# Shared ScalarE tables, the first two MLP units interleaved, the last squares summed on TensorE, and small moves between engines in a one-core block kernel

## The edit

One table set that holds both Ln and Exp is loaded by hand ahead of the norms, after each stage that needs another one (Silu, Sin, Gelu). The first two units of the MLP are computed block by block together. In the groups 0 (after `wout`) and 5 (the last norm) the square of the last block isn't added by GpSimd: TensorE sums it as a second accumulating product, in group 0 in bank 5. The copy of the rotary key into the 8 heads moves from GpSimd to ScalarE. In each layer VectorE takes the queries ahead of two remainders (`blo` 6, 7) that no product needs before `wo`. The last scaling of all 8 output blocks is on VectorE.

```diff
+LN_EXP = "natural_log_exp_and_others"
+        direct = {0: ring["x", 0, KB - 1], 5: ring["x", 5, KB - 1]}
+        def adds(n):
+            return n - (n > direct[0])
+        def sum_bank(g):
+            return bank[5 if g == 0 else 7]
...
             def group_sum(g, acc, bk):
-                pe.wait_ge(sq_added, ring["y" if g == 1 else "x", g, KB - 1] + 1)
-                return pe.matmul(bk[:, :], const("ones"), acc[:, :], start=True, stop=True)
+                if g not in direct:
+                    pe.wait_ge(sq_added, adds(ring["y" if g == 1 else "x", g, KB - 1] + 1))
+                    return pe.matmul(bk[:, :], const("ones"), acc[:, :], start=True, stop=True)
+                n = direct[g]
+                pe.wait_ge(sq_added, adds(n))
+                pe.matmul(bk[:, :], const("ones"), acc[:, :], start=True, stop=False)
+                pe.wait_ge(xsq_ready, n + 1)
+                return pe.matmul(bk[:, :], const("ones"), sqr[n % 2][:, :], start=False, stop=True)
...
+            def first_two(job, o):
+                for k in range(2):
+                    pe.wait_ge(lo_ready, job.u0 + k + 1)
+                    pe.wait_ge(taken, taken_0 + o + k - 1)
+                for s in blocks:
+                    pe.wait_ge(a_lo, a_lo_0 + s + 1)
+                    c = slice(s * P, (s + 1) * P)
+                    for k in range(2):
+                        x = (job.u0 + k) % 2
+                        mm = passes(bank[(o + k) % 2][:, :], whi[x][:, c], wlo[x][:, c], blk(ahi, s), blk(alo, s), s == 0, s == KB - 1)
+                        if s == KB - 1:
+                            mm.then_inc(unit_done, 1)
             for j, (up, down) in enumerate(mlp_jobs()):
-                for b in range(KB):
-                    unit(up.u0 + b, ..., (lambda s: (a_lo, a_lo_0 + s + 1)) if j + b == 0 else None)
+                if j == 0:
+                    first_two(up, first_out[up.name])
+                for b in range(0 if j else 2, KB):
+                    unit(up.u0 + b, first_out[up.name] + b, ahi, alo, blocks)
...  (scalar: the same line at seven places: after the first Silu, before the latent scan, after the
...   gates' Silu, after Sin, after the Gelu of v, after the Gelu of u, in the last job of the FFN)
+            act.preload_act_table_set(LN_EXP)
...  (scalar, after the vts copies, before the split of uk)
+                act.wait_ge(kr_ready, kr_ready_0 + l + 1)
+                act.wait_ge(unit_done, JOB[f"uk{l}"].u0)
+                act.activation(kh[0:64, :].rearrange("p (h t) -> p h t", h=MH),
+                               tt[0][0:64, :].unsqueeze(1).broadcast_to((64, MH, LAT)), ACT.Identity).then_inc(kr_copied, 1)
...  (vector)
                 split(JOB[f"uv{l}"].u0)
-                for b in range(2):
-                    dve.wait_ge(mix_hi, mix_hi_0 + 8 * l + b + 1)
-                    dve.tensor_tensor(blk(blo, 6 + b), rt[b][:, :], blk(bhi, 6 + b).bitcast(F32), ALU.subtract).then_inc(mix_lo, 1)
                 query_taken(0)
                 query_taken(1)
                 split(JOB[f"uq{l}"].u0)
                 maxima(0)
                 maxima(1)
+                for b in range(2):
+                    ...   (the same two remainders)
...
-            for b in range(5):
+            for b in range(KB):
                 dve.tensor_tensor(blk(pf, b), blk(pf, b), rsx[:, :], ALU.mult).then_inc(fin_dve, 1)
...  (gpsimd)
-                for b in range(1, KB):
+                for b in range(1, KB - 1 if g in direct else KB):
                     add(("x", g, b), accx)
...
-                pool.wait_ge(kr_ready, kr_ready_0 + l + 1)
                 pool.wait_ge(unit_done, JOB[f"uk{l}"].u0)
-                pool.tensor_copy(kh[0:64, :]..., tt[0][0:64, :]...).then_inc(kr_copied, 1)
...
-            for b in range(5, KB):
-                pool.tensor_tensor(blk(pf, b), blk(pf, b), rsx[:, :], ALU.mult).then_inc(fin_pool, 1)
```

More of the change, by code:

```diff
@@ L891, in _ @@
             for b in range(KB):
[L892 to L895, removed]
+                sp_.wait_ge(fin_dve, fin_dve_0 + b + 2)
                 sp_.dma_start(out[b * P:(b + 1) * P, :], blk(pf, b)).then_inc(out_stored, 16)
@@ L1425, in _ @@
                     head_sum(2 * k + 1)
-            group_sum(0, accx, bank[7]).then_inc(gsum_full, 1)
+            group_sum(0, accx, sum_bank(0)).then_inc(gsum_full, 1)
             blocks = range(KB)
+            def first_two(job, o):
[10 more added lines that the diff above has]
+                            mm.then_inc(unit_done, 1)
             for j, (up, down) in enumerate(mlp_jobs()):
-                for b in range(KB):
-                    unit(up.u0 + b, first_out[up.name] + b, ahi, alo, blocks, (lambda s: (a_lo, a_lo_0 + s + 1)) if j + b == 0 else None)
+                if j == 0:
+                    first_two(up, first_out[up.name])
+                for b in range(0 if j else 2, KB):
+                    unit(up.u0 + b, first_out[up.name] + b, ahi, alo, blocks)
                 for b in range(KB):
@@ L1444, in _ @@
                     elif i == 6:
-                        pe.wait_ge(sq_added, ring["c", l, 4] + 1)
+                        pe.wait_ge(sq_added, adds(ring["c", l, 4] + 1))
                         pe.wait_ge(grs_ready, g + 1)
@@ L1528, in scores @@
                     if m == 2:
-                        pe.wait_ge(mix_lo, mix_lo_0 + 8 * l + 1)
+                        pe.wait_ge(mix_t, mix_t_0 + 2 * l + 1)
                     elif m > 2:
@@ L1568, in _ @@
                     if m == 0:
-                        pe.wait_ge(mix_lo, mix_lo_0 + 8 * l + 2)
+                        pe.wait_ge(mix_t, mix_t_0 + 2 * l + 2)
                         pe.wait_ge(uv_taken, l + 1)
@@ L1930, in square @@
                 if n >= 2:
-                    act.wait_ge(sq_added, n - 1)
+                    act.wait_ge(sq_added, adds(n - 1))
                 act.activation(sqr[n % 2][:, :], src, ACT.Square, scale=scale).then_inc(xsq_ready, 1)
@@ L1950, in group_rs @@
                 act.wait_ge(gsum_full, gsum_full_0 + g + 1)
-                act.activation(lnb[:, :], bank[7][:, :], ACT.Ln, bias=EPS, scale=1.0 / D).then_inc(gln, 1)
+                act.activation(lnb[:, :], sum_bank(g)[:, :], ACT.Ln, bias=EPS, scale=1.0 / D).then_inc(gln, 1)
                 act.wait_ge(gln, g + 1)
@@ L2043, in _ @@
                         act.activation(vsq[b][:, :], blk(pf, i), ACT.Square).then_inc(v_sq, 1)
+                        if b == 1:
+                            act.preload_act_table_set(LN_EXP)
                     elif i == 8:
@@ L2062, in _ @@
                         act.activation(blk(pf, i), blk(pf, i), ACT.Gelu_apprx_tanh).then_inc(u_gelu, 1)
+                        if i == 11:
+                            act.preload_act_table_set(LN_EXP)
                 for b in range(2):
@@ L2131, in _ @@
                         if j == 2:
+                            if b == 0:
+                                act.preload_act_table_set(LN_EXP)
                             stream_block(dn.name, b)
@@ L2789, in _ @@
                     dve.tensor_tensor(rt[b][:, :], rt[b][:, :], blk(pf, 10 + b), ALU.mult).then_inc(mix_t, 1)
-                split(JOB[f"uv{l}"].u0)
-                for b in range(2):
-                    dve.wait_ge(mix_hi, mix_hi_0 + 8 * l + b + 1)
-                    dve.tensor_tensor(blk(blo, 6 + b), rt[b][:, :], blk(bhi, 6 + b).bitcast(F32), ALU.subtract).then_inc(mix_lo, 1)
                 def query_taken(h):
@@ L2799, in query_taken @@
                     dve.tensor_tensor(blk(qh, h), query_bank(h)[:, :], ropeq[:, :], ALU.mult).then_inc(taken, 1)
+                split(JOB[f"uv{l}"].u0)
                 query_taken(0)
@@ L2813, in _ @@
                 maxima(1)
+                for b in range(2):
+                    dve.wait_ge(mix_hi, mix_hi_0 + 8 * l + b + 1)
+                    dve.tensor_tensor(blk(blo, 6 + b), rt[b][:, :], blk(bhi, 6 + b).bitcast(F32), ALU.subtract).then_inc(mix_lo, 1)
                 for m in range(n_att):
@@ L2906, in add @@
                 if n:
-                    pool.wait_ge(sq_added, n)
+                    pool.wait_ge(sq_added, adds(n))
                 pool.tensor_tensor(acc[:, :], acc[:, :], sqr[n % 2][:, :], ALU.add).then_inc(sq_added, 1)
             def group(g):
-                for b in range(1, KB):
+                for b in range(1, KB - 1 if g in direct else KB):
                     add(("x", g, b), accx)
@@ L2934, in _ @@
                     add(("c", l, i), accq if i < 3 else acckv)
-                pool.wait_ge(kr_ready, kr_ready_0 + l + 1)
                 pool.wait_ge(unit_done, JOB[f"uk{l}"].u0)
-                pool.tensor_copy(kh[0:64, :].rearrange("p (h t) -> p h t", h=MH),
-                                 tt[0][0:64, :].unsqueeze(1).broadcast_to((64, MH, LAT))).then_inc(kr_copied, 1)
                 if l == 0:
@@ L2953, in _ @@
             group(5)
-            pool.wait_ge(fin_dve, fin_dve_0 + 1)
-            pool.wait_ge(grs_ready, 6)
```

(2 more changed lines are left out.)

## The computation

```python
def rmsnorm(x, g):
    y = x * lax.rsqrt(jnp.mean(x * x, axis=-1, keepdims=True) + EPS)
    return y * g

# first block, after the token mixers (y_lat: ssd half and 8 normed, gated heads)
x = x + g1 * (y_lat @ w_out)
x = x + g2 * jnp.square(jax.nn.relu(modulate(rmsnorm(x, norm2_g), sh2, sc2) @ w1)) @ w2
x = rmsnorm(x, final_g)
# second block
for l in range(2):
    h = rmsnorm(x, mix_norm[l])
    p = h @ w_in[l]                                   # 384 | 256 | 32 | 256 | 512
    a = mla_mixer(p[..., :384], p[..., 384:640], p[..., 640:672], ...)
        # q = rmsnorm(.) @ w_uq, k and v = rmsnorm(.) @ w_ukv, 8 heads, the rotary key
        # (32 wide) is the same for all heads; softmax; o = p @ v
    b = pool_mixer(p[..., 672:928], w_pool[l], pool_scale[l])      # windowed means
    c = sg_mixer(p[..., 928:], sg_norm[l], w_s[l], b_s[l])         # gelu, norm, mix over 128 tokens
    x = x + jnp.concatenate([a, b, c], -1) @ w_o[l]
    h = rmsnorm(x, ffn_norm[l])
    x = x + (silu(h @ w_gate[l]) * (h @ w_up[l])) @ w_down[l]
x = rmsnorm(x, final_norm)
```

## Where the time went without the edit

| what | value |
|---|---|
| time, median of 3 runs | 2407.49 us |
| profiled execution, its own time | 2413.18 us |
| span of its trace | 2411.4 us |
| TensorE busy | 2274.1 us (94%) |
| VectorE, ScalarE, GpSimd busy | 1344.9, 976.4, 182.2 us |
| mean granted TensorE clock | 0.98 |
| granted clock, 853 to 859 us (start of the MLP) | 0.50 |
| granted clock, 1280 to 1284 us (before the key product) | 0.50 |
| granted clock, 1296 to 1300 us (key product) | 0.57 |

### One profiled run, no edit

The page is one execution under the profiler, slowest core; times in us unless marked ns, Lnnn a source line. Parts: engine busy times, 40 slices in busy tenths (PEclk is TensorE's granted clock), DMA queues, the critical chain, the costliest instruction groups (busy, mean ns, idle before and its releaser), DMA issues.

```text
span 2411.4 us, 31110 instructions
## 1 busy us (share of the span) xinstructions
PE 2274.1 (94%) x12442; PEld 1821.8 (76%) x12442; DVE 1344.9 (56%) x2090; ACT 976.4 (40%) x1593; POOL 182.2 (8%) x157
## 2 busy tenths in 40 slices
PE   3999999988998989999998999999999899999997
PEld 2798886755886768888876578888887558888885
DVE  8677777686775355443455644344454654434445
ACT  3555554444329342332444643222245454222222
POOL 0000000000100100000213020000011302000002
PEclk9999999998999989999999999999999999999998
DMA  6344426532544222222321022233232102322222
GB/s 261 105 131 132 175 79 199 172 100 70 163 147 160 96 81 96 97 97 95 101 91 53 27 65 94 98 99 99 97 104 79 53 18 81 103 96 96 96 94 81
DMA packets 117104, 252.27 MB, mean 105 GB/s; under 512 B 45088, under 2 KB 49952, under 8 KB 116192
## 3 DMA queue, kind: packets, MB, share of 16 engines
q1 hardware_dynamic: 102672, 215.14, 27.3%
q0 software_dynamic: 5136, 18.88, 2.4%
q10 hardware_dynamic: 9152, 16.26, 2.0%
HBM read 225.07 MB, written 25.17 MB: 104 GB/s over the span
## 4 chain that ended last, share of the span: by engine, by line
PE 84%; DVE 6%; ACT 5%; issue 2%; DMA 1%; SPq 1%; POOL 0%; ACTq 0%; DVEq 0%
PE bank L1371 19%; PE bank L1372 19%; PE bank L1373 19%; PE bank L987 8%; PE bank L986 3%; PE bank L1532 2%; PE bank L1252 2%; PE bank L1545 1%; DMA modw<-in_w_mod 1%; PE bank L1082 1%; PE bank L1084 1%; PE bank L1083 1%; PE bank L1289 1%; DVE wlo L2559 1%; PE bank L1574 1%
## 5 line engine op out<-in xcount | busy, mean ns | idle before, releaser
L1872 ACT ACTIVATE whi<-raw 128x1024 fp32r<-128x1024 f32 (+1 forms) x268 | 278.6, 1041 | 902.5 <-PE bank L1373 898.0
L1371 PE MATMUL bank<-ahi,whi 128*128 128x512 f32 x1152 | 454.4, 394 | 9.0 <-DVE alo L2673 6.0
L1372 PE MATMUL bank<-alo,whi 128*128 128x512 f32 x1152 | 450.7, 391 | 0.0
L1373 PE MATMUL bank<-ahi,wlo 128*128 128x512 f32 x1152 | 450.5, 391 | 0.0
L2559 DVE TENSOR_TENSOR wlo<-raw,whi 128x1024 fp32r<-128x1024 f32 (+1 forms) x268 | 328.4, 1226 | 131.6 <-ACT whi L1872 131.2
L1371 PE MATMUL bank<-bhi,whi 128*128 128x512 f32 x736 | 286.5, 389 | 0.0
L1372 PE MATMUL bank<-blo,whi 128*128 128x512 f32 x736 | 286.3, 389 | 0.0
L1373 PE MATMUL bank<-bhi,wlo 128*128 128x512 f32 x736 | 286.3, 389 | 0.0
L1371 PEld LDWEIGHTS bank<-ahi,whi 128*128 128x128 f32 x1152 | 217.6, 189 | 60.3 <-issue 11.4
L1372 PEld LDWEIGHTS bank<-alo,whi 128*128 128x128 f32 x1152 | 217.6, 189 | 46.0 <-issue 1.4
L1373 PEld LDWEIGHTS bank<-ahi,wlo 128*128 128x128 f32 x1152 | 217.6, 189 | 45.6
(11 more groups left out here) (437 smaller groups left out, 3658.2 us busy)
## 6 DMA issues: line engine op xcount, KB each, us to landing
raw<-in_s_gu SPq DMA_DIRECT2D x88, 512.0 KB, 3.3
raw<-in_s_qkvx SPq DMA_DIRECT2D x34, 512.0 KB, 3.9
late_modw<-in_w_mod POOLq DMA_DIRECT2D x32, 512.0 KB, 3.9
raw<-in_s_up SPq DMA_DIRECT2D x32, 512.0 KB, 3.3
raw<-in_s_down SPq DMA_DIRECT2D x32, 512.0 KB, 3.2
raw<-in_s_dn SPq DMA_DIRECT2D x32, 512.0 KB, 3.3
raw<-in_s_win SPq DMA_DIRECT2D x24, 512.0 KB, 3.3
raw<-in_s_zg SPq DMA_DIRECT2D x16, 512.0 KB, 3.5
```

Of the source, the lines that this page charges most:

```text
L1371: pe.matmul(out, w_hi, x_hi, start=start, stop=False)
L1372: pe.matmul(out, w_hi, x_lo, start=False, stop=False)
L1373: return pe.matmul(out, w_lo, x_hi, start=False, stop=stop)
L1872: act.activation(whi[u % 2][:, 0:width[u + 2] * P], raw[u % 2][:, 0:width[u + 2] * P], ACT.Identity).then_inc(hi_ready, 1)
```

## On the chip

Faster: a run takes 1.3% less time than it did.

The changed kernel takes 2376.15 us (median of 4 runs, 2373.70 to 2377.22) against 2408.53 us of the kernel before beside it (2404.82 to 2409.74): a ratio of 0.9867, 95% interval 0.9850 to 0.9884, or 32.4 us less. Its trace has a span of 2371.9 us.

The account below looks back on a forecast made before the run. TensorE is busy 94% of the span, so only its waits and slow stretches can be won. Terms 12 + 3 + 4 + 4.5 + 0.5 + 1 + 4.5, some 29, 28 taken: 2379.5 us, 8 in 10 between 2370 and 2390.

Parts of the forecast that it names:

- Norms before the key product: Table loads ahead of the key product: TensorE's wait vanishes in both layers (7.9 us), 4 us of half clock return; 12 us.
- Norm before the first input product: Table loads in front of the first input product: their removal clears TensorE's 3.0 us wait there.
- Head norms: TensorE's waits for head squares: about 4 of 7.7 us go; TensorE soon bounds the stage, the new load costs 1.3.
- Rotary key: Key copy moved to ScalarE: waits for keys shrink 1.2 us a layer, plus 2 us of clock in all; 4.5 together.
- Queries first: Queries ahead of two remainders in each layer: the wait only moves, as the same VectorE work precedes the softmax; 0 to 1 us.
- Start of the MLP: First MLP units: norm ready 4 us earlier, but half clock and unit 2's 3.6 us split wait; net 1 to 2 us.
- Tail: End of the kernel: GpSimd's add (1.27) and a load (1.28) go, products overlap (1.1), scaling loses contention (0.8); 4.5 us.

## Looking back

### Why the prediction of 2379.5 us was right, and which terms were not

**The main cause** of the 32.4 us is the shared table set. Put alone into the kernel before, the seven loads gave 22.2 us (2410.64 to 2388.45). Taken out of the changed kernel they cost 23.2 (2376.15 to 2399.33), or 20.5 by the ratios to the kernel before beside each (0.9867 and 0.9952). With them ScalarE loads a table 31 times instead of 66. These 35 loads of 1.283 us are 45 us of ScalarE, and the kernel's time fell by about half of that, since the rest didn't stand in TensorE's way. All the other parts of the change together are worth 11.3 us (2410.64 to 2399.33). The Trainium skill, "ScalarE: Activation LUTs", section "Table sets: the hidden batching unit", says that Ln followed by Exp needs one load in the set that holds both; the trace agrees: in the head norms of the changed kernel Exp starts 0.6 us after Ln, with no load between (744.53 and 745.15 us), where the kernel before has 1.9 us and a load (756.85 and 758.76).

**Norms before the key product: right.** For the two layers the prediction gave them 12 us, 8 of TensorE's waits and 4 of low clock behind them. With the loads alone, the stretch up to the transposes of `v` went from 57.57 to 53.47 us and from 237.00 to 232.88, and the way from there to the first wait in the key product, at full instead of half clock, from 15.46 to 12.80 and from 14.59 to 12.80: 4.1 + 4.1 + 2.7 + 1.8 = 12.7.

**Norm before the first input product: right.** 3.0 us expected of its table loads; with the loads alone the stretch from unit 2 of the MLP into that product fell from 353.54 to 350.80 us, by 2.7.

**Head norms: mis-sized, 4 for 6.7.** Of 7.7 us of TensorE's waits for head squares the prediction let 4 go: 1.3 it took off for the new load in front of the first square, and some 2.4 it left standing because TensorE would soon bound the stage. The load did cost 1.4 (the first wait grew from 0.9 to 2.3 us), but nothing else stayed: the other three waits, 6.8 together, went whole, and the stretch from the first head sum to unit 6 of `wout` fell from 44.13 to 36.05 us. Which of the four waits would stay could have been read from a window of the trace.

**Rotary key: mis-sized, 4.5 for some 8.** The mechanism held: with the copy of the rotary key on ScalarE, VectorE's split of the key weights is quicker, and TensorE waits 1.7 us for the keys in each layer instead of 3.6. But the prediction had GpSimd's pooling, which moves forward, hold the split at about 2.4 us, and it took 1.72 (1.23 alone, 3.64 beside GpSimd's copy). With the copy alone put back on GpSimd, the two stretches from the transposes of `v` past the first heads took 8.0 us more: 3.9 of it is the longer waits (2.4 predicted for both layers), 4.1 the slower stretch behind them (2 predicted), where the granted clock was 0.57 and not 1.00 in the first layer. A second pair of traces agrees: the kernel before with the loads alone against the changed kernel with the remainders ahead of the queries has 7.8 us there. The kernel with the copy put back took 2382.81 us, 6.7 more, or 2.6 by the ratios to the kernel before, which is within the noise of the runs. The size thus comes from the traces.

The Trainium skill, "SBUF — State Buffer", section "Who interferes with whom", says that an instruction of VectorE with two SBUF inputs contends with one of GpSimd that reads SBUF, over ports which are locked for one of them, and that ScalarE waits on nobody. The traces agree. In the kernel before, the split started at 1290.62 us and ended at 1294.26, 1.1 us after GpSimd's copy (1293.18), near its length alone. In the changed kernel it started at 1268.20 and ended at 1269.91, again 1.1 us after the instruction of GpSimd that it met on its way (an add, 1267.77 to 1268.83); the next add of GpSimd, 1268.91 to 1270.83, took 1.92 us instead of 1.06. ScalarE's part of the split took 1.06 us beside GpSimd's instructions in both kernels, as it did at 751 us in the changed one, where GpSimd did nothing. So the split loses about what is left of the GpSimd instruction that it meets: here 2.4 us to the long copy, and 0.5 to a short add.

**Queries first: the step failed.** The prediction said 0 to 1 us gained by taking the queries ahead of the two remainders, since the same VectorE work stands ahead of the first softmax. TensorE's wait did move, from the scores to the transposes, but as one wait of 2.5 us in place of 1.5 and 0.7, and in the trace of the changed kernel the clock fell to 0.71 behind it. With the remainders ahead again the stretch from the key product's first wait past the first heads took 28.2 us in each layer instead of 29.8. The fall is no certain cost: over four traces with queries first it came in four of eight layers, and in the others the stretch took 28.1. The kernel with the remainders ahead took 2374.52 us, too near to 2376.15 to be told apart.

**Start of the MLP: the interleaving right, the stretch mis-sized, 1 to 2 for 4.0.** From unit 6 of `wout` to unit 2 of the MLP, 81.14 us became 77.16. The loads alone gave 1.4 of it, and with the last square added by GpSimd again 2.9 were lost. The interleaving has no part in it: in turn, the two units took 15.74 us and not 15.98, as interleaved unit 2 has to wait 2.9 us for its split (3.6 in the prediction). What the prediction set against the earlier norm, a longer time at half clock, didn't come there: the low stretch at the start was 6.8 us long in the changed kernel, 13.7 before. It did come behind the wait for unit 2, though not in the trace of the changed kernel: in three of five traces with the units interleaved the clock fell there, and in two of these the way from unit 2 to the transposes of `v` took 1.9 and 3.2 us longer than in the changed kernel.

**Tail: mis-sized, 4.5 for 6.5.** The last stretch fell from 18.75 to 12.25 us: 1.3 for the load, 2.3 for the sum on TensorE (measured by undoing it), and so 2.9 for the scaling, for which the prediction had 0.8. The scaling wasn't undone by itself, but the timelines hold both halves of it. Beside GpSimd VectorE took 6.29 us for five blocks, three of them at 1.75 us each; alone it took 4.91 for all eight, 0.6 apart. And SyncE issues the output transfers in the order of the blocks: GpSimd had its three done by 2405.63 us, but their transfers stood behind that of VectorE's fifth block, done at 2406.78. The issuing took 7.44 us and takes 4.55.

**The sum.** In the order of the prediction its terms miss by 0.7, -0.3, 2.7, 3.5, -3.7 (0.5 gained, 3.2 lost), 3.0 (against the 1 in its sum) and 2.0 us: 7.9 on 29.5, which gives 37.4. The traces have 38.7 behind the first head sum, less 1.4 in front of it. The timed medians differ by 32.4 us only, so that the time came out 3.4 us under the forecast, inside the range of 2370 to 2390. Some of that nearness is luck: the terms for the rotary key and for the queries are off by 3.5 and -3.7 us, which cancels, and the traces overstate the gain. The profiled execution of the kernel before took 2413.18 us, 4.7 over the median of its timed runs, and that of the changed kernel 2373.70, 2.4 under its own: together the 7 us by which the spans (39.5 apart) differ more than the medians. Where the other executions spent their time isn't on record. But in the eight traces the nearly unchanged first 740 us took from 740.0 to 749.8, and the changed kernel's trace is free of two falls of the clock that others have behind the same waits. The sizes above are those of single traces, and one fall of the clock more or less changes such a size by some 2 us.

### What to carry to other kernels

Look for Ln and Exp in turn on ScalarE, and count the table loads that stand in front of a TensorE wait: here 35 loads saved bought 20 to 23 us, and no move of work bought as much. A GpSimd instruction on SBUF beside a VectorE subtraction that TensorE waits for is worth moving to ScalarE, even when it is no shorter there. Interleaving the first two units wins nothing where the third can't have its weights until both are done, and a wait made longer, by that or by joining two short waits into one, can cost the clock. Where two engines share a last step whose results go out in order, look at which result the transfers stand behind.

### What the runs showed of the hardware that was not expected

The clock falls at different places in runs of the same instructions. From the start to the first head sum, where nearly nothing is changed, eight traces took 740.0 to 749.8 us; the extremes are the changed kernel without the loads and the one with the MLP's units in turn. Between 500 and 600 us their windows read (us, PE busy, granted clock, DMA share, GB/s), in that order:

```profile
500.00:600.00 100.00, 86.57 (x918) 0.93 0.24 65
```

```profile
500.00:600.00 100.00, 89.66 (x830) 0.81 0.25 67
```

A difference of 5 us between two traces there says nothing of a change at the end of the kernel; cuts at the same product do. Even behind them the clock differs after equal waits. After the 2.3 us wait for the first head square it fell in two of six traces, where the way from the first head sum to unit 6 of `wout` took 1.7 us more, and after the 2.9 us wait for unit 2's split of the MLP in three of five. After the wait of 2.2 to 2.5 us at the first transposes it fell in six of ten layers. A copy of 64x4096 float32 took 3.60 us on GpSimd and 3.62 on ScalarE.
